# A two-phase ranking: queries of all tokens first, choices and gate tables second

## Chip, core and metric

One core of one Trainium2 chip. The time is that of one execution of the program on the device, in microseconds (us). Engines: PE is TensorE (PEld its weight loads), DVE VectorE, ACT ScalarE, POOL GpSimd, SP the engine that issues most DMAs.

## What is computed

One layer over 128 context and 512 latent tokens: modulation, differential attention and Fourier mixing, a merge, and then the part that matters here, a product-key retrieval over 128 x 128 experts:

```python
q = (hf @ w_query).reshape(T, N_PEER_HEADS, 2, PEER_KEY_DIM // 2)
s = jnp.einsum('thpk,hpnk->thpn', q, sub_keys)
s1, i1 = lax.top_k(s[:, :, 0], PEER_TOPK)
s2, i2 = lax.top_k(s[:, :, 1], PEER_TOPK)
cand = (s1[..., :, None] + s2[..., None, :]).reshape(T, N_PEER_HEADS, PEER_TOPK * PEER_TOPK)
...
top_s, pos = lax.top_k(cand, PEER_TOPK)
idx = jnp.take_along_axis(cand_idx, pos, axis=-1)
g = jax.nn.softmax(top_s.astype(jnp.float32), axis=-1).astype(h.dtype)
...
    a = jax.nn.gelu(jnp.einsum('tkd,td->tk', expert_u[ix], hx), approximate=False)
    return jnp.einsum('tk,tkd->td', gx * a, expert_v[ix])
```

There are 640 tokens, 8 heads, two key halves of 128 keys, and 16 choices for each head.

## The kernel before

The 640 tokens are five blocks of 128. Every engine runs a program written out by hand; semaphores alone tie them together, and each engine takes its instructions in order. The order of PSUM banks comes from a list of jobs (`_phase2_jobs`, L94), of which job number i waits until the engine that empties bank i - 4 has done so.

After the attention the **merge** (L1570) makes ten outputs of eight four-pass f32 products with 512 columns. VectorE adds the residual and makes h2 (`make_h2`, L1061); ScalarE squares (L735). Then the five blocks of h2 are turned by TensorE and copied to h2T by ScalarE (L746).

The **ranking** goes block by block in the order 1, 2, 3, 4, 0. For each block and each of four groups g of two heads TensorE makes four 128 x 128 query tiles of eight f32 products (`query`, L1588), ScalarE copies them (L768), TensorE multiplies them by the keys (`score`, L1600) and VectorE finds the best 16 keys of each half (`key_tops`, L1099 to 1119) and the best 16 pairs (`pair_tops`, L1126 to 1151). Then `select` (L1153 to 1188) turns ranks into key numbers by one-hot products, and `gate_weights` makes the softmax weights.

Three blocks (n = 1, 2, 3 of the order) get **dense gates**: for each token, a 128 x 128 table of gates over all experts. A quad is four tokens, and a block has 32. TensorE makes differences of chosen column numbers (`differences`, L1625), ScalarE turns them into one-hot rows by a square and a Relu (`one_hot`, L753 and L756), VectorE makes the other factor (`gate_rows`, L1208), GpSimd does so for each fourth quad (L509), TensorE multiplies the two (`dense_gates`, L1648), and ScalarE copies the result to gbuf (L762). Gates of block n are made while block n + 1 of the order is queried and ranked: in TensorE's loop two query steps lie between quads, and VectorE's `ranking` takes quads by shares within its steps. SP writes gbuf to a table in DRAM in halves of a block (L399). Blocks 4 and 0 are left to sparse rows: GpSimd fetches expert rows by index (L489), VectorE multiplies them.

The **expert loop** goes over 128 groups of experts, two in an iteration. TensorE makes scores with rounded (f32r) products of high and low parts (`products3`, L1677 to 1679), ScalarE applies Gelu, VectorE multiplies by the gates that SP reloads (gate_in) and makes the low part C_lo (L1260), and TensorE sums over V. VectorE does four sparse rows beside each. Ahead of its first iteration VectorE clears the accumulators (L1325) and waits for h2 of block 4, which goes through DRAM (L420).

## Time and profile before

| | us |
|---|---|
| median of 3 runs (lowest, highest) | 1839.8 (1834.8, 1840.1) |
| the profiled execution | 1839.3 |
| its span, first to last instruction | 1837.4 |
| busy: TensorE, VectorE, GpSimd, ScalarE | 1713, 1504, 894, 681 |
| mean granted TensorE clock | 0.972 of full speed |
| moved by DMA | 519 MB |

The page's chain of waits, followed back from the end, is 56% TensorE and 24% VectorE. A line number in a row is that of the kernel before. A busy TensorE is not one at its peak; an idle engine costs nothing unless another waits for it. "arena" and "arena_w" are two large tiles out of which most names are cut, so rows name them and not the parts.

### The profile page before, as it was taken

To read this page: it belongs to the slowest core of one execution; us is meant where nothing else is said; L and a number is where in the kernel's file an instruction comes from. 1 tells how busy PE (TensorE), PEld (TensorE's weight loads), DVE (VectorE), ACT (ScalarE), POOL (GpSimd) and SP (SyncE) were. 2 spreads that over 40 slices of the span, in tenths; PEclk is the share of its full clock that TensorE was granted. 3 is DMA by queue.
4 is the path that set the end of the run, shared out by engine and by line. 5 is a ranking of instruction groups with operands and counts; after the bars stand their busy time and mean duration, and the time that the engine had idled before them with its cause. 6 is when DMAs were issued, how large, how long until landed. Compare 5 with 4: busy or idle time off the path is not lost.

```text
span 1837.4 us, 29856 instructions
## 1 busy us (share of the span) xinstructions
PE 1713.2 (93%) x9910; PEld 1478.5 (80%) x9910; DVE 1504.0 (82%) x3041; ACT 681.2 (37%) x1135; POOL 894.2 (49%) x742
## 2 busy tenths in 40 slices
PE   4999988988999997699999999999999999999994
PEld 2676766457888886599999999999999999999993
DVE  0732266338897989899999999999999999999997
ACT  1212255010677673233333333333333333333331
POOL 1111000000343433477887788788666666666661
PEclk8999989999999998899999999999999999999997
DMA  9455102400065448899999999999999999999993
GB/s 357 164 188 205 47 1 112 186 35 1 19 133 113 106 93 237 320 396 408 403 404 389 407 407 407 402 402 404 406 403 397 405 405 399 397 408 407 404 394 136
DMA packets 253672, 519.34 MB, mean 283 GB/s; under 512 B 113956, under 2 KB 130980, under 8 KB 252454
## 3 DMA queue, kind: packets, MB, share of 16 engines
q1 hardware_dynamic: 178144, 247.43, 38.0%
q0 software_dynamic: 73728, 268.47, 36.9%
q10 hardware_dynamic: 1734, 2.60, 0.4%
q8 instruction: 38, 0.62, 0.1%
q14 instruction: 28, 0.22, 0.0%
HBM read 486.97 MB, written 31.46 MB: 282 GB/s over the span
## 4 chain that ended last, share of the span: by engine, by line
PE 56%; DVE 24%; issue 13%; DMA 4%; ACT 2%; DVEq 1%; POOL 0%; SPq 0%; POOLq 0%; PEldq 0%; ACTq 0%
DVE arena L1285 13%; PE ps L1679 9%; PE ps L1678 9%; PE ps L1677 9%; PE ps L1594 6%; PE ps L1575 4%; PE ps L1648 4%; PE ps L1414 2%; DMA arena_w<-in_w_mod 2%; PE ps L1418 2%; PE ps L1415 2%; PE ps L1512 2%; DMA arena_w<-in_w_in 1%; DVE C_lo L1260 1%; PE ps L1536 1%
## 5 line engine op out<-in xcount | busy, mean ns | idle before, releaser
L1677 PE MATMUL ps<-hT_hi,U_hi 128*128 128x384 f32 x1024 | 344.7, 337 | 11.7 <-DVE U_lo L1230 11.7
L1679 PE MATMUL ps<-hT_hi,U_lo 128*128 128x384 f32 x1024 | 344.6, 337 | 0.0
L1678 PE MATMUL ps<-hT_lo,U_hi 128*128 128x384 f32 x1024 | 344.0, 336 | 0.0
L1677 PE MATMUL ps<-V_hi,C_hi 128*128 128x512 f32 x768 | 300.1, 391 | 17.4 <-DVE C_lo L1260 17.4
L1679 PE MATMUL ps<-V_hi,C_lo 128*128 128x512 f32 x768 | 302.3, 394 | 0.0
L1678 PE MATMUL ps<-V_lo,C_hi 128*128 128x512 f32 x768 | 302.1, 393 | 0.0
L786 ACT CAST V_hi<-V_in 128x1024 fp32r<-128x1024 f32 x128 | 135.1, 1055 | 240.3 <-PE ps L1679 200.8
L823 ACT ACTIVATE act_t<-ps 128x384 f32<-128x384 f32 x128 | 63.0, 493 | 394.7 <-PE ps L1679 360.5
L1677 PEld LDWEIGHTS ps<-hT_hi,U_hi 128*128 128x128 f32 x1024 | 193.1, 189 | 16.8 <-issue 11.9
L489 POOL DMA_INDIRECT arena<-in_expert_v,idxn x128 | 159.1, 1243 | 93.3 <-DVE arena L1285 42.7
L489 POOL DMA_INDIRECT arena<-in_expert_u,idxn x128 | 164.7, 1287 | 81.3 <-issue 32.1
L1678 PEld LDWEIGHTS ps<-hT_lo,U_hi 128*128 128x128 f32 x1024 | 193.1, 189 | 4.9
L509 POOL TENSOR_SCALAR arena<-iota,arena 128x128 f32<-128x128 f32 x96 | 92.4, 974 | 208.6 <-PE ps L1648 128.7
L1679 PEld LDWEIGHTS ps<-hT_hi,U_lo 128*128 128x128 f32 x1024 | 193.0, 188 | 0.0
L1677 PEld LDWEIGHTS ps<-V_hi,C_hi 128*128 128x128 f32 x768 | 144.9, 189 | 45.5 <-DVE C_lo L1260 18.1
L1679 PEld LDWEIGHTS ps<-V_hi,C_lo 128*128 128x128 f32 x768 | 144.8, 189 | 30.6
L1285 DVE SCALAR_TENSOR_TENSOR arena<-arena,dots 128x1024 f32<-128x1024 f32 x128 | 164.9, 1288 | 4.7
L1678 PEld LDWEIGHTS ps<-V_lo,C_hi 128*128 128x128 f32 x768 | 144.8, 189 | 27.9
L1235 DVE TENSOR_TENSOR V_lo<-V_in,V_hi 128x1024 fp32r<-128x1024 f32 x128 | 156.6, 1223 | 11.7 <-ACT V_hi L786 9.1
L1230 DVE TENSOR_TENSOR U_lo<-U_in,U_hi 128x1024 fp32r<-128x1024 f32 x128 | 156.0, 1220 | 2.4 <-ACT U_hi L779 1.3
L1274 DVE SCALAR_TENSOR_TENSOR arena<-arena 128x1024 f32<-128x1024 f32 x128 | 153.6, 1219 | 3.1 <-DMA arena<-h_scratch 3.1
L779 ACT CAST U_hi<-U_in 128x1024 fp32r<-128x1024 f32 x128 | 134.2, 1048 | 39.7 <-DMA U_in<-in_expert_uT 30.5
(255 smaller groups left out, 3230.1 us busy)
## 6 DMA issues: line engine op xcount, KB each, us to landing
U_in<-in_expert_uT SPq DMA_DIRECT2D x128, 512.0 KB
V_in<-in_expert_v SPq DMA_DIRECT2D x128, 512.0 KB
arena_w<-in_w_mod SPq DMA_DIRECT2D x12, 2048.0 KB, 12.3
gates_scratch<-arena_w SPq DMA_DIRECT2D x6, 4096.0 KB, 20.9
gate_in<-gates_scratch SPq DMA_DIRECT2D x128, 192.0 KB
arena_w<-in_w_in SPq DMA_DIRECT2D x4, 2048.0 KB, 8.8
arena_w<-in_w_query SPq DMA_DIRECT2D x1, 7168.0 KB, 21.1
arena_w<-in_w_out SPq DMA_DIRECT2D x2, 2048.0 KB, 8.4
```

Source lines behind the costliest of these rows:

```text
L489: pool.indirect_dma_start(out=rowr[row], out_offset=None, in_=table, in_offset=bass.IndirectOffsetOnAxis(ap=idxn[:, g, row:row + 1], axis= ...
L509: ins = pool.tensor_scalar(rhs1[AIDED][:, t, :], iota[:, :], selT[:, b % 2, 0, at:at + 1], selT[:, b % 2, 1, at:at + 1], ALU.is_equal, ALU ...
L779: act.copy(U_hi[:, r], U_in[:, r]).then_inc(s_uhi, 1)
L786: act.copy(V_hi[:, r], V_in[:, r]).then_inc(s_vhi, 1)
L1230: dve.tensor_tensor(U_lo[:, r], U_in[:, r], U_hi[:, r].bitcast(f32), ALU.subtract).then_inc(s_ulo, 1)
L1235: dve.tensor_tensor(V_lo[:, r], V_in[:, r], V_hi[:, r].bitcast(f32), ALU.subtract).then_inc(s_vlo, 1)
L1274: dve.scalar_tensor_tensor(out=rowr[q], in0=rowr[q], scalar=1.0, in1=h2row[k], op0=ALU.mult, op1=ALU.mult, accum_out=dst).then_inc(s_used, 1)
L1285: dve.scalar_tensor_tensor(out=accS[:, k], in0=rowr[q], scalar=c, in1=accS[:, k], op0=ALU.mult, op1=ALU.add).then_inc(s_used, 1)
L1594: last = nc.tensor.matmul(out[:, j * P:(j + 1) * P], wq[:, k, c:c + P] if k < 7 else wq7[:, c:c + P], h2T[:, k, b * P:(b + 1) * P], start= ...
L1677: nc.tensor.matmul(out, hi, rhi, start=start, stop=False)
L1678: nc.tensor.matmul(out, hi, rlo, start=False, stop=False)
L1679: return nc.tensor.matmul(out, lo, rhi, start=False, stop=stop)
```

## The change

The queries become a phase of their own. All 640 tokens are taken head by head: 32 jobs of one head, one key half and half of the tokens (320 columns), each with eight times three rounded products of high and low parts. The high and low parts of h2 and of the query weights are made by ScalarE and VectorE, in four pieces of the weights. The scores of a head are made between the products of the next head, into four banks. VectorE ranks two (head, block) pairs at a time as they come (`key_tops`), and puts the pair steps of an earlier head pair between them.

In the second phase VectorE runs `choose` five times (the last pair steps, the selection, the weights), with quads of dense gates between the steps; TensorE does nothing but the gates, with four banks for them in place of two. The last half block of the gate table is written in four cuts with a semaphore each. The first U tiles are loaded ahead of the gates, h2 of block 4 stays in memory, the accumulators are cleared by GpSimd, and the final norm's residual goes to a tile of its own (`late`).

```diff
+GROUPS = PH * NBLK // 2
+GCUT = (0, 24, 56, 88, 128)
...
 def _phase2_jobs():
+    order = ["m0", "m1", "m2", "T0", "m3", "T1", ("merge", 4, 0), "T2", ("merge", 4, 1), "T3", "T4"]
...
-    B1, B2 = Banks(_phase1_jobs(), 8), Banks(_phase2_jobs(), 4)
+    B1, B2 = Banks(_phase1_jobs(), 8), Banks(_phase2_jobs(), 8)
...
         def _(sp):
-            sp.dma_start(wq, w_query_v[:, 0:7, :]).then_inc(s_wq, 16)
-            sp.dma_start(wq7, w_query_v[:, 7, :]).then_inc(s_wq7, 16)
-            sp.dma_start(keys, keysT).then_inc(s_keys, 16)
+            sp.dma_start(wq_in[0], w_query_v[:, :, 0:NC]).then_inc(s_wq[0], 16)
...
+            sp.wait_ge(s_score, PH * NBLK)
+            for j in range(2):
+                load_u(j, j)
...
+                    if b < NDEN or half == 0:
+                        sp.dma_start(to, gbuf[:, :, t0:t0 + P // 2]).then_inc(s_gout[half], 16)
+                        continue
+                    for r in range(len(GCUT) - 1):
+                        rows_ = slice(GCUT[r], GCUT[r + 1])
+                        sp.dma_start(to[:, rows_], gbuf[:, rows_, t0:t0 + P // 2]).then_inc(s_gpart[r], 16)
+            sp.wait_ge(s_gout[0], 16 * NDEN)
+            sp.wait_ge(s_gout[1], 16 * (NDEN - 1))
+            sp.wait_ge(s_gpart[0], 16)
             for j in range(2):
                 load_v(j, j)
                 load_gates(j, j)
...
         def _(pool):
             def fetch(table, i, g, count, row, first):
+                if first and row == 2:
+                    pool.wait_ge(s_gq, QUADS * NDEN)
+                if first and row == 3:
+                    pool.wait_ge(s_gate, NBLK)
+                if first and row == 6:
+                    pool.wait_ge(s_gout[0], 16 * NDEN)
+                    pool.wait_ge(s_gout[1], 16 * (NDEN - 1))
+                    pool.wait_ge(s_gpart[2], 16)
...
-            pool.wait_ge(s_fill2, B2.total)
-            for half in range(2):
-                pool.wait_ge(s_gout[half], 16 * NDEN)
             sixteen(expert_u, 0, 0, 0, True)
+            pool.memset(cutout(XO, 2 * D), 0.0).then_inc(s_acc0, 1)
...
         def _(act):
+            for q in range(NDEN * QUADS):
+                b, p = q // QUADS + 1, q % QUADS
+                if b >= 2 and p in (0, HALFQ):
+                    act.wait_ge(s_gout[p // HALFQ], 16 * (b - 1))
+                act.wait_ge(s_gq, q + 1)
+                act.copy(gbuf[:, :, p * QUAD:(p + 1) * QUAD],
+                         ps[:, 2 + q % 4, :].rearrange("p (t n) -> p n t", t=QUAD)).then_inc(s_gev, 1)
+                if q + LR - 1 < NDEN * QUADS:
+                    one_hot(q + LR - 1)
+                if b < NDEN and p == 12:
+                    share_exps(b)
+                if b < NDEN and p == 26:
+                    sel_out(b + 1)
+                if b == NDEN and p in (6, 20):
+                    share_exps(b + (p > 6))
+                if b == NDEN and p in (10, 14):
+                    split_u(p // 14, p // 14, 1)
...
                     act.wait_ge(s_a, n + 1)
+                    if first and j == 0:
+                        act.wait_ge(s_gpart[2], 16)
...
         def _(dve):
-            for n, b in enumerate(ORDER):
-                bd = n if 1 <= n <= NDEN else 0
-                ranking(n, b, bd, (1, 2, 1), (0, 1, 0), (1, 1, 1, 2))
-                gate_weights(n)
+            query_low(1, range(KD))
+            for i in range(GROUPS):
+                key_tops(i, (i % NBLK, i // NBLK - 1) if i >= NBLK else None)
+                for ci, i0 in ((2, 2), (3, 7)):
+                    if 0 <= i - i0 < 4:
+                        query_low(ci, range(2 * (i - i0), 2 * (i - i0) + 2))
+            choose(0, 0, 0, 0, (0, 0))
+            choose(1, 1, 2, 3, (2, 6))
+            choose(2, 2, 2, 3, (2, 6))
+            choose(3, 3, 1, 2, (1, 1))
+            choose(4, 3, 1, 2, (1, 1))
+            split_u(0, 0)
+            split_u(1, 1)
...
-            dve.wait_ge(s_gate, NBLK)
-            dve.wait_ge(s_gq, QUADS * NDEN)
-            dve.memset(cutout(XO, 2 * D), 0.0).then_inc(s_acc0, 1)
-            dve.wait_ge(s_acc0, 1)
             experts(0, False, dot_row(0))
...
         def _(pe):
+            def query(m):
+                h, z_, w = m // 4, m // 2 % 2, m % 2
...
+                if m >= 4:
+                    pe.wait_ge(s_qev, m - 3)
                 for k in range(KD):
...
+                    last = products3(ps[:, 4 + m % 4, 0:HT2], wq_hi[ci][:, k, cols], wq_lo[ci][:, k, cols],
+                                     hT_hi[:, k, tok], hT_lo[:, k, tok], k == 0, k == KD - 1)
+                    step = m % 4 * KD + k
+                    if h and step % 6 == 5 and step < 6 * NBLK:
...
+                        score((h - 1) * NBLK + step // 6)
...
+            selT_fill(1)
+            for q in range(LR - 1):
+                differences(q)
+            for q in range(NDEN * QUADS):
+                dense_gates(q)
+                if q + LR - 1 < NDEN * QUADS:
+                    differences(q + LR - 1)
+                if q % QUADS == 25 and q // QUADS + 1 < NDEN:
+                    selT_fill(q // QUADS + 2)
```

Three places show how instructions move. The first is one group of VectorE's ranking in the first phase, with the pair steps of an earlier head pair (lines of the changed kernel: L1217, 1223, 1226, 1234 and 1240 are key steps; the rest are pair steps).

```order
L1217 MAX arena<-ps 128x8 [waits s_score]
L1217 MAX arena<-ps 128x8
L1174 TENSOR_TENSOR arena<-arena 128x2x16
L1175 TENSOR_TENSOR arena<-arena 128x2x8
L1176 TENSOR_TENSOR arena<-arena 128x2x56
L1223 MATCH_REPLACE arena<-arena,ps 128x128 [waits s_step] x4
L1226 MAX_INDEX arena<-arena,ps 128x8 x4
L1184 MAX arena<-arena 128x8 [waits s_step] x2
L1234 MAX arena<-arena 128x8 [waits s_step] x4
L1189 MATCH_REPLACE arena<-arena 128x80 [waits s_step] x2
L1191 MAX_INDEX arena<-arena 128x8 x2
L1240 MAX_INDEX arena<-arena 128x8 [waits s_step] x4
```

The numbers of key and pair steps are those of before, but no gate rows stand among them any more. The second place is VectorE in the last block of the second phase, the start of the choice n = 3 (L1301 are gate rows, L1184 to 1201 pair steps, L1249 to 1263 the head of the selection, L1268 and 1271 its one-hot products).

```order
L1301 TENSOR_SCALAR arena_w<-iota,arena 128x128 [waits s_gq,s_selT]
L1301 TENSOR_SCALAR arena_w<-iota,arena 128x128 x3
L1184 MAX arena<-arena 128x8 [waits s_step] x2
L1301 TENSOR_SCALAR arena_w<-iota,arena 128x128 [waits s_gq]
...
L1189 MATCH_REPLACE arena<-arena 128x80 [waits s_step] x2
L1191 MAX_INDEX arena<-arena 128x8 x2
L1196 MAX arena<-arena 128x8 [waits s_step] x2
L1201 MAX_INDEX arena<-arena 128x8 [waits s_step] x2
...
L1301 TENSOR_SCALAR rhs_more<-iota,arena 128x128 [waits s_gq,s_selfill,s_step]
...
L1268 TENSOR_TENSOR arena<-arena,places 128x2048
L1271 TENSOR_TENSOR arena<-arena 128x2048 [waits s_step]
```

Gate rows now stand between the steps of a choice, and each waits for an earlier quad's product on TensorE. The third place is SP's queue from the gate table to the loop, in the changed kernel.

```order
L395 DMA U_in<-in_expert_uT 128x1024 [waits s_score]
L416 DMA gates_scratch<-arena_w 128x128x64 [waits s_gev] x5
L420 DMA gates_scratch<-arena_w 128x24x64 [waits s_gev]
L420 DMA gates_scratch<-arena_w 128x32x64 x2
L420 DMA gates_scratch<-arena_w 128x40x64
L399 DMA V_in<-in_expert_v 128x1024 [waits s_gpart0,s_gout1,s_gout0]
L403 DMA gate_in<-gates_scratch 128x384
L395 DMA U_in<-in_expert_uT 128x1024 [waits s_ulo] x2
L434 DMA late<-x_scratch 128x1024 [waits s_gpart3,s_spill,s_gpart2,s_gpart1]
L399 DMA V_in<-in_expert_v 128x1024 [waits s_vlo] x2
```

Before, six whole halves of the table came first, then the first U tiles, and V and gates waited for all of the table; now U stands first, and V and gates are issued after the first of four cuts.

## Rows read from the trace of the kernel before

**Rows 1.** The page's head.
```profile
span 1837.4 us, 29856 instructions
```

**Rows 2.** Busy time by stage: one-block queries, three blocks with gates, tail, expert loop.
```profile
core 0: us, PE busy (x) PEld busy (x) DVE busy (x) ACT busy (x) POOL busy (x), PEclk, DMA share, GB/s
399.70:458.20 58.50, 49.94 (x433) 48.80 (x433) 42.61 (x232) 3.82 (x7) 0.00 (x0) 0.98 0.01 1
458.20:696.10 237.90, 229.09 (x1825) 207.92 (x1826) 206.24 (x998) 167.01 (x306) 92.44 (x96) 0.99 0.41 90
696.10:753.60 57.50, 28.46 (x200) 27.66 (x199) 53.21 (x230) 12.75 (x14) 14.19 (x10) 0.78 0.90 281
753.60:1819.50 1065.90, 1058.10 (x5328) 961.58 (x5328) 1033.12 (x1282) 376.07 (x511) 745.82 (x568) 1.00 1.01 394
```

**Rows 3.** The chain of waits in order of time: start, length, piece.
```profile
319.85 65.68 PE ps L1575 x153
...
394.25 3.63 PE ps L1584 x16
...
407.93 1.13 PE ps L1604 x8
...
750.74 1.14 DVE U_lo L1230
...
753.55 0.79 PE ps L1677
```

**Rows 4.** TensorE's timeline in the loop's first iteration: start, length, instruction.
```profile
760.31 0.39 PE L1679 MATMUL ps<-V_hi,C_lo 128*128 128x512 f32 x1
760.54 0.34 PE L1677 MATMUL ps<-hT_hi,U_hi 128*128 128x384 f32 x1
760.71 0.34 PE L1678 MATMUL ps<-hT_lo,U_hi 128*128 128x384 f32 x1
```

**Rows 5.** VectorE's timeline in the first block's ranking.
```profile
409.10 0.89 DVE L1103 MAX8 arena<-ps 128x8 f32<-128x128 f32 x4 [15.02 <-PE ps L1604]
...
413.85 0.17 DVE L1126 TENSOR_TENSOR arena<-arena 128x32 f32<-128x32 f32 x1
...
440.98 0.17 DVE L1126 TENSOR_TENSOR arena<-arena 128x32 f32<-128x32 f32 x1
...
443.42 0.17 DVE L1157 COPY gsum<-arena 128x8 f32<-128x8 f32 x1
...
457.81 0.29 DVE L1196 TENSOR_TENSOR gates<-arena,gsum 128x128 f32<-128x128 f32 x1
```

**Rows 6.** Groups of instructions, VectorE, 100 to 320 us: the low parts of w_in.
```profile
L938 DVE TENSOR_TENSOR w_lo<-arena_w,w_hi_next 128x512 fp32r<-128x512 f32 x24 | 14.7, 685 | 43.8 <-ACT w_hi_next L589 43.8
```

**Rows 7.** ScalarE's timeline at a pair of quads whose inputs were ready.
```profile
469.51 0.59 ACT L762 COPY arena_w<-ps 128x512 f32<-128x512 f32 x1 [1.00 <-PE ps L1648]
...
470.63 0.63 ACT L756 ACTIVATE arena_w<-arena_w 128x512 f32<-128x512 f32 x1
471.17 0.57 ACT L762 COPY arena_w<-ps 128x512 f32<-128x512 f32 x1
```

**Rows 8.** Timelines: a quad on VectorE, quads on GpSimd, a one-hot product on VectorE.
```profile
518.12 1.11 DVE L1208 TENSOR_SCALAR arena_w<-iota,arena 128x128 f32<-128x128 f32 x4
519.15 2.28 DVE L1176 TENSOR_TENSOR arena<-arena,places 128x2048 bf16<-128x2048 bf16 x1
...
509.91 3.29 POOL L509 TENSOR_SCALAR arena<-iota,arena 128x128 f32<-128x128 f32 x4 [7.53 <-PE ps L1648]
518.77 7.16 POOL L509 TENSOR_SCALAR arena<-iota,arena 128x128 f32<-128x128 f32 x4 [5.58 <-PE ps L1648]
```

**Rows 9.** DMA issues: engine, operation, KB each, median us from issue to landing.
```profile
gates_scratch<-arena_w SPq DMA_DIRECT2D x6, 4096.0 KB, 20.9
...
arena_w<-in_w_query SPq DMA_DIRECT2D x1, 7168.0 KB, 21.1
...
arena<-in_keysT SPq DMA_DIRECT2D x1, 1024.0 KB, 26.6
```

More of the change, by code:

```diff
@@ L94, in _phase2_jobs @@
 def _phase2_jobs():
+    order = ["m0", "m1", "m2", "T0", "m3", "T1", ("merge", 4, 0), "T2", ("merge", 4, 1), "T3", "T4"]
     jobs = []
-    for b in range(NBLK):
-        jobs += [(("merge", b, half), "dve") for half in range(2)]
-    for b in range(NBLK):
-        jobs += [(("h2T", b, half), "act") for half in range(2)]
-    def query(b, g):
-        return [(("query", b, g), "act"), (("score", b, g), "dve")]
-    jobs += query(ORDER[0], 0) + query(ORDER[0], 1)
-    for n, b in enumerate(ORDER):
-        jobs += query(b, 2) + query(b, 3)
-        if n + 1 < NBLK:
-            jobs += query(ORDER[n + 1], 0) + query(ORDER[n + 1], 1)
+    for o in order:
+        if isinstance(o, tuple):
+            jobs.append((o, "dve"))
+        else:
+            kind = "merge" if o[0] == "m" else "h2T"
+            jobs += [((kind, int(o[1]), half), "dve") for half in range(2)]
     return jobs
@@ L228, in program @@
[L228 to L232 removed]
+                for lo in (WO + 16384, CO + 12288) for w in range(2)]
@@ new lines, in _ @@
+            dve.wait_ge(s_bc, 4 * MOD_CH)
+            for half in range(2):
+                merge(0, half)
+            for half in range(2):
+                merge(1, half)
+            make_h2(0)
+            query_low(0, range(0, KD // 2))
+            for half in range(2):
+                merge(2, half)
+            make_h2(1)
+            query_low(0, range(KD // 2, KD))
+            turned_low(0)
+            for half in range(2):
+                merge(3, half)
+            make_h2(2)
@@ L1600, in score @@
-            def score(b, g):
-                out = bank2("score", b, g)
-                pe.wait_ge(s_act2, B2.emptied(B2.pos[("query", b, g)])[1])
-                for j in range(4):
-                    last = nc.tensor.matmul(out[:, j * P:(j + 1) * P], qTq[:, j, :], keys[:, 4 * g + j, :],
-                                            start=True, stop=True)
-                last.then_inc(s_fill2, 1)
-            def whole_query(b, g):
-                for j in range(4):
-                    query(b, g, j)
-                score(b, g)
+            for b in range(3):
+                for half in range(2):
+                    merge(b, half)
```

536 lines of the change are left out of this document (283 added, 253 removed).

## The prediction

> **What bounds the kernel now.** I read the page's head first, then the busy time by stage, then the chain of waits, then the timelines of the engines that the chain names. The span is 1837.4 us [rows 1]; the profiled execution took 1839.3 us with the 1.9 us around it, and the median of the runs shown is 1839.8, so the two can be used for one another. The stages [rows 2] show a kernel with a different limit in each. The expert loop from 753.6 us on keeps TensorE busy for 1058 of 1066 us at a full clock, and the change leaves its work alone. So the time is decided by when the first weighted sum of the loop starts: 753.55 us [rows 3]. Ahead of it lie the merge (to 385.5 us [rows 3]), the queries of the first token block, three blocks in which TensorE does queries and dense gates together (229 of 238 us busy [rows 2]) and a tail of 57 us in which VectorE ranks the last block alone (53 of 57.5 us busy [rows 2]). VectorE is busy for 302 of the 354 us between 399.7 and 753.6. The reader should see that before the change VectorE's ranking runs beside TensorE's queries and ScalarE's gates, and that the transfer of the gate table lies beside the ranking of the last block.
>
> **Merge.** The same ten outputs, 65.7 us, now with the transposed blocks T0 to T2 among them. A block costs 1.8 us (half of the row x16 [rows 3]), so the merge ends at 390.9 and T3 at 392.7. The first query, which waits for nothing else, starts there.
>
> **Queries.** 640 four-pass products become 32 jobs of 8 x 3 products with 320 columns. No row has that width. Two neighbours do [rows 4]: a 512-column rounded product starts 0.23 us after the one before, a 384-column one 0.17. By proportion 320 columns cost 0.145 us; the upper bound is 0.17, if a weight load sets a floor. I take 0.145, since both rows lie on one line through zero. A job is 3.5 us, a head 13.9, and five score pairs at 0.57 (half of 1.13 [rows 3]) make 16.7 us a head. Head 0 has T4 and its evacuation in it (1.8 and 1.5): it ends at 409.9. Two scores of it are ready 6.3 us later, at 416.2.
>
> VectorE then ranks 20 groups of two (block, head) pairs. The key part takes 4.75 us (409.10 to 413.85 [rows 5]), the pair part 2.4 (440.98 to 443.42 [rows 5]). The first five groups have no pair part; with eight low parts of the next weights (0.69 each [rows 6]) they need 29 us, while TensorE needs 33.4 for their ten scores, so they end with TensorE at 449.6. The other 15 need 7.15 each, 107.3, and eight more low parts 5.5: VectorE is the bound, and the phase ends at **562.4**. TensorE alone would be done at 530, so the cheaper products buy nothing here: at 0.17 us the end moves by some 3 us, through the first groups only.
>
> **First choice.** It stands alone: the last pair part (2.4) and the selection with the weights (443.42 to 458.10 [rows 5], 14.7), 17.1 us, in which the other engines wait. To 579.5.
>
> **Second phase.** 96 gate quads. TensorE, without queries, is no longer the bound. ScalarE does three passes for each quad: a copy, a square and a Relu that waits for the square, and where all inputs were ready one round took 1.66 us (469.51 to 471.17 [rows 7]). 96 rounds are 159.4 us; the start costs 4.7 (transposes, a copy, three squares with Relu), and four exponentials, two copies of the selections and two casts of U some 3.8: 167.9. VectorE has a part of it: a quad is 1.1 us [rows 8], a choice 17.1. In the first two blocks it needs 24 x 1.1 + 17.1 = 43.5 us against ScalarE's 53, and hides. The third block has two choices, 60.6 us against 53; four prepared quads (6.6 us) cover most of that, so 1 us is left. GpSimd makes each fourth quad, 3.3 us alone, but 7.2 us where it meets VectorE's one-hot products [rows 8]. ScalarE asks for one each 6.6 us, and 7.2 with 0.9 of TensorE behind it is 1.5 too long. I add 3 us between 0 (it is hidden by the quads in hand) and 13 (eight meetings). The last gates are out at **751.4**, 55 us later than before, when 696.1 began the tail [rows 2].
>
> **Tail.** It loses its cover: no ranking is left, and the accumulator's clearing and the reload of h2, which were on the chain, go away but leave only transfers. The last write of the gate table, 20.9 us before [rows 9], is cut in four on SP's queue. The V, gate and U tiles stand behind it in the same queue; that the queue delivers in order I read from the 7 MB of query weights, landed 21.1 us after issue, and the 1 MB of keys behind it, 26.6 [rows 9]. GpSimd now issues four sparse rows at the last gates and two more behind the third cut, where it used to wait for the whole table. At the loop's 394 GB/s [rows 2] a row is 1.33 us, six are 8.0. The engines are full in either case, so I add them whole; if they slip between, 0. Then V and gates twice and U: 1.97 MB, 5.0 us. A cast, the difference of U, a dot and the low part of C follow: 1.0 and 2.8 (750.74 to 753.55 [rows 3]). 20.9 + 8.0 + 5.0 + 3.8 are 37.7 us. The first sum starts at **789.1**, 35.5 us later than 753.55. The loop then takes what it took. Sum: 1839.3 + 35.5 = **1875 us**.
>
> **What else moves.** SP's queue now loads the query weights in four pieces of 2 MB, a quarter of the 9 MB that it had ahead of the merge; each piece is asked for a head pair or more (33 us) before its use, and 2 MB at 394 GB/s are 5.3 us. The keys stand behind the second piece and are due at 416. The first two U tiles move ahead of the gate table and cost nothing there. ScalarE casts the weights and empties the query banks in the first phase; it was busy for 4 of 58 us in the stage that is most like it [rows 2], so this hides. On GpSimd, the row fetches queue behind its last quad and then behind new waits on the last gates, on the last choice and on the third cut; VectorE's dots wait for them, but C's low part waits longer. TensorE's clock falls to the lower level, 1.2 GHz, when it idles through the first choice, as it did in the tail (granted 0.78 of full speed [rows 2]); its first quads then take twice as long, which the 4.7 us of the start mostly cover.
>
> The memset moves to GpSimd's queue behind 16 row fetches; it delays the next fetch by about VectorE's 1.8 us, which eight rows in hand cover. The spilled x1 is reloaded behind the four cuts, 3 MB or 8 us of transfer that used to lie in the tail; if the loop's second iteration waits for V behind it, up to 5 us more. I take 0 and keep 5 for the range.
>
> **A rule weighed.** The rows show GpSimd's quad going from 3.3 to 7.2 us when VectorE's one-hot product runs through it [rows 8]. The Trainium skill, SBUF — State Buffer, in its rules on the shared port pair, says that this pair is an exclusive lock and that the second to ask is blocked until the first is done. By that rule each of the eight one-hot stretches of the second phase would hold up a quad in full, and the sum would be that of the first rival; with TensorE's lead it is 1875. The trace agrees with the rule as far as 7.2 against 3.3 us goes.
>
> **Rivals.**
> - *GpSimd's quads set the pace.* Each of the eight one-hot stretches stretches a quad, 8 x 1.65 = 13 us in place of my 3: **1885**. For it: every block of before shows such a long quad. Against: TensorE may run a quad ahead of ScalarE, which takes up most of 1.5 us.
> - *The cuts work.* V and gates land right behind the first cut, and only ScalarE's wait for the third cut is left: 88 of 128 rows of 20.9 us, 14.4, with 5 for Gelu, product, cast and low parts. The tail is 19 in place of 38: **1856**. Against: the order of landing in the query weights.
> - *Not slower: interleaving makes the pair parts free.* In the first phase the independent key and pair steps alternate; if a step is long only for its dependence, a paired group costs 4.75, and 15 x 2.4 = 36 us go: **1839**. It decides from about 5 us a group downward. Against: the steps of before already start back to back, 2.4 us without an idle stretch.
>
> **How the numbers follow.** Forecast 0.72 (its own range 1863 to 1886: 0 or 8 us for rows, 0 to 6 for GpSimd, 0 to 5 for the loop's start), GpSimd's pace 0.11, short tail 0.10, free pair parts 0.04, the rest 0.03 on the slow side. The range reaches over the second and third: 1856 to 1892. A measurement of this kernel can tell 0.3%, 5.5 us, from no change. Faster would need the free pair parts and another gain at once, 0.03; within 0.3% 0.03; slower 0.94.
>
> **What would show it.** Right: VectorE nearly without idle from about 450 to 580 and TensorE waiting for it; a round of 1.66 us on ScalarE in the second phase; last gates at 745 to 757; some 30 us or more from there to the first sum, with V's cast waiting for a DMA; the loop's length as before. Wrong: groups well under 7 us, the round well off 1.66, V landing soon after the last gates, or a loop that runs at another pace.

## The result and the profile after

The changed kernel takes 1863.6 us, median of 4 runs (1858.6 to 1865.1), and the kernel before 1840.0 beside it: a ratio of 1.0129, interval 1.0101 to 1.0156, so it is slower by 23.6 us. The profiled execution took 1865.1 us, 25.9 more than that of before [rows 1]. The page's head:

```profile
span 1863.0 us, 28968 instructions
```

Busy time by stage, cut where the prediction has its steps (first query product, end of the groups that TensorE paces, end of the key phase, of the first choice, last gates, first weighted sum):

```profile
core 0: us, PE busy (x) PEld busy (x) DVE busy (x) ACT busy (x) POOL busy (x), PEclk, DMA share, GB/s
388.50:444.70 56.20, 54.64 (x388) 54.39 (x386) 40.30 (x192) 16.94 (x35) 0.54 (x1) 1.00 0.39 141
444.70:554.00 109.30, 81.40 (x553) 78.72 (x552) 109.30 (x772) 12.27 (x27) 0.00 (x0) 0.88 0.03 11
554.00:571.10 17.10, 0.00 (x0) 0.00 (x0) 16.34 (x48) 0.31 (x1) 0.00 (x0) 0.50 0.00 0
571.10:738.10 167.00, 152.18 (x971) 110.89 (x972) 146.21 (x475) 158.34 (x297) 95.12 (x98) 0.97 0.58 127
738.10:777.10 39.00, 7.74 (x45) 7.41 (x43) 5.71 (x9) 6.56 (x9) 7.38 (x9) 0.64 1.02 316
777.10:1842.00 1064.90, 1059.73 (x5328) 962.46 (x5328) 1028.65 (x1279) 377.85 (x509) 746.85 (x568) 1.00 1.01 396
```

Read it beside [rows 2], where one stage has TensorE, VectorE and ScalarE busy together (229, 206 and 167 of 238 us). Now each stage has an engine that is nearly always busy: TensorE in the first groups (54.6 of 56.2), VectorE in the key phase (109.3 of 109.3), VectorE alone in the first choice, ScalarE in the second phase (158.3 of 167.0, with TensorE's 152.2 and VectorE's 146.2 close behind), and after the last gates no engine but the DMAs (share 1.02). The loop is what it was.

| step | forecast, us | measured, us |
|---|---|---|
| first query product | 392.7 | 388.5 |
| scores of the first two pairs ready | 416.2 | 411.7 |
| five groups done | 449.6 | 444.7 |
| end of the key phase | 562.4 | 554.0 |
| end of the first choice | 579.5 | 571.1 |
| last gates | 751.4 | 738.1 |
| first weighted sum | 789.1 | 777.1 |
| from there to the span's end | 1083.8 | 1085.9 |

VectorE's timeline in the key phase, the starts of the last two groups and of the first choice (start, length, instruction):

```profile
540.16 0.87 DVE L1217 MAX8 arena<-ps 128x8 f32<-128x128 f32 x4
...
547.10 0.86 DVE L1217 MAX8 arena<-ps 128x8 f32<-128x128 f32 x4
...
554.04 0.17 DVE L1174 TENSOR_TENSOR arena<-arena 128x32 f32<-128x32 f32 x1
```

A group with pair steps takes 6.94 us, without idle time. ScalarE's timeline in the second phase, one round with all inputs ready:

```profile
581.20 0.57 ACT L833 COPY arena_w<-ps 128x512 f32<-128x512 f32 x1
581.67 0.60 ACT L799 ACTIVATE arena_w<-ps 128x512 f32<-128x512 f32 x1
582.30 0.63 ACT L802 ACTIVATE arena_w<-arena_w 128x512 f32<-128x512 f32 x1
582.84 0.57 ACT L833 COPY arena_w<-ps 128x512 f32<-128x512 f32 x1
```

The round is 1.64 us, as [rows 7] had it (1.66). GpSimd's quads in the third block; the first runs beside the second pass of a one-hot product of VectorE, the second and the last beside both passes of one:

```profile
684.92 3.95 POOL L532 TENSOR_SCALAR arena<-iota,arena 128x128 f32<-128x128 f32 x4 [3.12 <-PE ps L1775]
691.46 6.33 POOL L532 TENSOR_SCALAR arena<-iota,arena 128x128 f32<-128x128 f32 x4 [2.59 <-PE ps L1775]
...
721.33 6.34 POOL L532 TENSOR_SCALAR arena<-iota,arena 128x128 f32<-128x128 f32 x4 [2.57 <-PE ps L1775]
```

The chain of waits from the last gates to the first sum (start, length, piece):

```profile
737.54 0.59 ACT arena_w L833
...
738.15 0.37 SPq L420
...
738.56 3.97 SPq L420
...
742.58 10.29 SPq L420
...
752.91 4.22 SPq L420
...
757.23 12.33 DMA V_in<-in_expert_v
...
769.66 0.04 ACT V_hi L822
...
770.72 1.28 ACT L855
...
772.02 0.50 ACT act_t L855
...
776.59 0.47 DVE C_lo L1362
```

"SPq L420" is SP in the issue of the four cuts. They hold it for 19.0 us, though one write of 4 MB is issued in 0.4 us elsewhere:

```profile
710.21 0.37 SPq L416 DMA_DIRECT2D gates_scratch<-arena_w  x1
738.15 18.98 SPq L420 DMA_DIRECT2D gates_scratch<-arena_w  x4
```

So V is issued behind the last cut, and lands at 769.6. Its cast, the load of Gelu's table (the row "ACT L855"), Gelu, the product, two dots with the difference of U between them, and the low part of C stand behind it, 7.5 us. A second path ends at the same time. The third U tile is issued behind V and lands at 773.1, and its cast is done 0.1 us before VectorE turns to its difference (timelines of ScalarE and VectorE):

```profile
773.13 1.04 ACT L815 CAST U_hi<-U_in 128x1024 fp32r<-128x1024 f32 x1 [0.62 <-DMA U_in<-in_expert_uT]
...
774.23 1.22 DVE L1323 TENSOR_TENSOR U_lo<-U_in,U_hi 128x1024 fp32r<-128x1024 f32 x1
```

So an earlier V alone can gain almost nothing.

### The profile page after: what moved, and what is told of

Its sections match the earlier page's. It is cut to its first block, busy times and chain, and to the rows that moved or that the text cites. A ratio compares the mean times of both kernels' runs of the same rounds, so it can differ in the third digit from the quotient of the medians.

```text
span 1863.0 us, 28968 instructions
## 1 busy us (share of the span) xinstructions
PE 1700.6 (91%) x9398; PEld 1443.7 (77%) x9398; DVE 1521.9 (82%) x3079; ACT 695.7 (37%) x1178; POOL 889.6 (48%) x743
## 4 chain that ended last, share of the span: by engine, by line
PE 46%; DVE 22%; issue 14%; DMA 8%; ACT 6%; SPq 1%; DVEq 1%; POOL 0%; POOLq 0%; ACTq 0%; PEldq 0%
PE ps L1698 10%; PE ps L1697 10%; PE ps L1696 10%; DVE arena L1385 9%; DMA U_in<-in_expert_uT 4%; PE ps L1670 4%; DVE V_lo L1328 3%; ACT arena_w L833 2%; ACT arena_w L799 2%; DMA arena_w<-in_w_mod 2%; PE ps L1511 2%; PE ps L1515 2%; PE ps L1512 2%; PE ps L1609 2%; DMA arena_w<-in_w_in 1%
## 5 line engine op out<-in xcount | busy, mean ns | idle before, releaser
L512 POOL DMA_INDIRECT arena<-in_expert_u,idxn x128 | 176.7, 1380 | 77.7 <-issue 32.0
L855 ACT ACTIVATE act_t<-ps 128x384 f32<-128x384 f32 x128 | 63.0, 493 | 381.4 <-PE ps L1698 369.0
L1696 PEld LDWEIGHTS ps<-V_hi,C_hi 128*128 128x128 f32 x768 | 145.3, 189 | 63.3 <-DVE C_lo L1362 35.8
L512 POOL DMA_INDIRECT rows_mid<-in_expert_u,idxn x64 | 110.9, 1732 | 26.2 <-issue 17.1
```

The lines of the kernel that those rows point to most:

```text
L512: pool.indirect_dma_start(out=rowr[row], out_offset=None, in_=table, in_offset=bass.IndirectOffsetOnAxis(ap=idxn[:, g, row:row + 1], axis= ...
L855: act.activation(act_t[:, j], ps[:, j, 0:TD], ACT.Gelu).then_inc(s_ge, 1)
L1696: nc.tensor.matmul(out, hi, rhi, start=start, stop=False)
```

## The experiments

The kernel before was timed beside them each time (1837.4 to 1839.4 us). For those that touch the tail a common measure is told: the start of the last gate copy, of the first weighted sum and of the fifth Gelu. From the fifth Gelu to the last (the 128th) every kernel that reloads x1 at the loop's start takes 1021.6 us, 8.31 a group, so for these what happens ahead of the fifth Gelu is what counts.

| kernel | last gate copy | first sum | fifth Gelu | last copy to fifth Gelu | median, us |
|---|---|---|---|---|---|
| before | 695.5 | 753.6 | 781.6 | 86.1 | 1840.0 |
| the change | 737.5 | 777.1 | 805.9 | 68.4 | 1863.6 |
| V on its own queue | 740.0 | 780.3 | 807.6 | 67.6 | 1862.7 |
| rows wait | 735.8 | 771.6 | 806.7 | 70.9 | 1865.4 |
| early choice | 710.1 | 749.2 | 778.3 | 68.2 | 1839.0 |
| late reload | 735.7 | 776.9 | 804.9 | 69.1 | 1875.8 |
| no last write | 743.7 | 764.7 | 798.5 | 54.8 | 1857.7 (one run) |
| early choice, late reload, C first | 713.4 | 747.2 | 775.8 | 62.4 | 1846.1 |
| the same, low parts on GpSimd | 708.8 | 743.5 | 771.9 | 63.1 | 1841.8 |
| combined | 711.9 | 737.1 | 781.6 | 69.7 | 1839.7 |
| combined, spread reload | 708.4 | 735.1 | 766.7 | 58.3 | 1832.2 |

**V on its own queue.**

```diff
-            sp.wait_ge(s_gpart[0], 16)
-            for j in range(2):
-                load_v(j, j)
-                load_gates(j, j)
...
+            act.wait_ge(s_gpart[0], 16)
+            for j in range(2):
+                act.dma_start(V_in[:, j], expert_v[j * P:(j + 1) * P, :]).then_inc(s_vin[j], 16)
+                act.dma_start(gate_in[:, j], gates_d[j]).then_inc(s_gin[j], 16)
             act.wait_ge(s_gpart[1], 16)
```

> Edit: the first two V tiles and gate tiles are issued from ScalarE's queue after the first cut of the gate table has landed, in place of SP's queue; nothing else. In the changed kernel the last gates are out at 738.2 us, SP is held in the issue of the four cuts until 757.1, V lands at 769.6 and the first sum is at 777.1. Theory 'queue order' (mine, the tail is made by V standing behind the four cuts): V lands within some 10 us of the last gates, ScalarE's Gelu then waits for the third cut only (88 of 128 rows, 13 to 20 us after the last gates), and with some 5 us of steps behind it the first sum starts at 756 to 764; TensorE sets the loop, so the total falls by 12 to 20 us. Rival 'bytes' (the DMA engines are full from the last gates to the end, and the same bytes must pass): the first sum may come early, but TensorE then waits in the first pairs of the loop and the total falls by less than 5 us.

Measured: 1862.7 us, ratio to before 1.0126 (1.0110 to 1.0143), so nothing was gained. V was issued 8.3 us after the last gates in place of 19.1, and Gelu ran when the third cut had landed, but the first sum started 40.3 us after the last copy. The chain of waits of this run tells why:

```profile
740.61 0.37 SPq L420
...
745.01 13.89 SPq L420
...
763.28 13.00 DMA U_in<-in_expert_uT
776.30 1.05 ACT U_hi L809
...
779.75 0.48 DVE C_lo L1360
780.27 0.79 PE ps L1694
```

The third U tile is issued behind the cuts, lands at 776.3, and VectorE splits it ahead of the low part of C. The step of V was taken out of the chain, and the next one in the same queue took its place. "Queue order" fell as a theory of V alone; the total came out as "bytes" had it, but the first sum was not early, so this run doesn't decide for it. The Trainium skill, DMA: Bandwidth & Descriptors, section "Issuing engines are not separate DMA queues", says that transfers from any issuing engine run on the same 16 DMA engines and that spreading them over issuers saves only the time of issuing; the trace agrees (V's issue came 10.8 us earlier behind the last gates, and no time was saved: 1862.7 against 1863.6 us).

**Rows wait for the table.**

```diff
+                if first and row == 0:
+                    pool.wait_ge(s_gpart[3], 16)
```

> Edit: GpSimd issues its first sparse rows only when the whole gate table has landed; nothing else. Theory 'six rows lie whole in the tail' (my term of 8.0 us): the table lands some 8 us earlier and V with it, the rows then come beside V, and the first sum is 4 to 8 us earlier than 777.1, the total 1856 to 1860. Rival 'rows slip between the small packets of the table': the table lands when it did, the rows come late, VectorE's dots wait for them, and the total is the same or up to 6 us more.

Measured: 1865.4 us (ratio 1.0140, 1.0123 to 1.0157). The cuts held SP for 13.0 us in place of 19.0. ScalarE's cast of V started 23.9 us after the last copy in place of 32.1, 8.2 earlier, and the third U tile landed 7.5 earlier: that is the 8.0 of the forecast. The first sum came 35.8 us after the last copy in place of 39.6, only 3.8 earlier, since VectorE's first two dots now waited for the rows. VectorE's timeline, with its idle time in brackets:

```profile
766.22 1.23 DVE L1376 SCALAR_TENSOR_TENSOR arena<-arena,arena_w 128x1024 f32<-128x1024 f32 x1 [3.03 <-DMA arena<-in_expert_u,idxn]
...
769.85 1.23 DVE L1376 SCALAR_TENSOR_TENSOR arena<-arena,arena_w 128x1024 f32<-128x1024 f32 x1 [1.25 <-DMA arena<-in_expert_u,idxn]
```

Then TensorE waited for the low part of C again. Its timeline:

```profile
771.61 0.80 PE L1698 MATMUL ps<-V_hi,C_hi 128*128 128x512 f32 x1 [27.54 <-DVE C_lo L1364]
...
795.87 0.80 PE L1698 MATMUL ps<-V_hi,C_hi 128*128 128x512 f32 x1 [5.02 <-DVE C_lo L1364]
```

The fifth Gelu is 70.9 us behind the last copy, 2.5 later than in the change. So the rows do hold up V and U by about 8 us, but putting them behind the table only moves the wait. The theory had the transfer right and not the total; the rival had the total and VectorE's wait, but the table didn't land when it did.

**Early choice.** TensorE's scores of heads 6 and 7 go block by block, and VectorE's program becomes:

```diff
-            for i in range(GROUPS):
+            for i in range(GROUPS - NBLK + 1):
                 key_tops(i, (i % NBLK, i // NBLK - 1) if i >= NBLK else None)
...
             choose(0, 0, 0, 0, (0, 0))
-            choose(1, 1, 2, 3, (2, 6))
-            choose(2, 2, 2, 3, (2, 6))
-            choose(3, 3, 1, 2, (1, 1))
-            choose(4, 3, 1, 2, (1, 1))
+            for n in range(1, NDEN + 1):
+                key_tops(15 + n, (n, 2), n, (2, 1))
+                choose(n, n, 1, 3, (2, 5))
             split_u(0, 0)
             split_u(1, 1)
+            key_tops(19, (4, 2))
+            choose(4, 0, 0, 0, (0, 0))
```

> Edit: TensorE makes the scores of the last two heads block by block, so VectorE can choose for the first block after its 16th group of keys in place of its 20th; the other four groups go between the gate quads of the second phase, and the choice of the last block (which has only sparse rows) comes after the last gates; three banks for gates in place of four. The U tiles are loaded in the third gate block. Theory 'idle engines' (the 17 us of the first choice and the last key groups before it leave ScalarE and TensorE without work; the second phase is bound by ScalarE's 1.63 us a quad): the first gates come 27 us earlier, the second phase keeps its 167 us within 4, the last gates are out at 709 to 715 in place of 738.2, the tail keeps its 39 us or loses up to 8 since row fetches come later, and the total is 1829 to 1842. Rival 'VectorE is the bound of the second phase': with about 48 us of its work in each block it falls behind ScalarE's 53, the second phase takes 175 to 185 us, and the total is 1845 to 1855.

Measured: 1839.0 us, ratio to before 1.0009 (0.9997 to 1.0021): nearly the whole loss is made good by the order of the work (the edit also takes one bank from the gates and loads the first U tiles later). Busy time by stage, second phase and tail:

```profile
core 0: us, PE busy (x) PEld busy (x) DVE busy (x) ACT busy (x) POOL busy (x), PEclk, DMA share, GB/s
543.30:710.70 167.40, 154.91 (x990) 114.61 (x989) 154.54 (x606) 157.76 (x295) 93.83 (x100) 0.96 0.61 135
710.70:749.20 38.50, 8.29 (x46) 7.96 (x45) 24.44 (x74) 6.85 (x9) 6.24 (x7) 0.63 1.03 309
```

VectorE now has 154.5 of 167.4 us and ScalarE 157.8: three groups of keys went into the second phase, and from the end of the first choice (541.9) it took 168.8 us in place of 167.1. The last gates are out 27.4 us earlier, of which 3.1 were there at the first score already (405.5 in place of 408.6). The tail kept its length though VectorE chose for the last block in it (24.4 us busy): it is covered again, but nothing gets shorter, since the transfers set it.

**Two products in place of three** in the query jobs:

```diff
-                    last = products3(ps[:, 4 + m % 4, 0:HT2], wq_hi[ci][:, k, cols], wq_lo[ci][:, k, cols],
-                                     hT_hi[:, k, tok], hT_lo[:, k, tok], k == 0, k == KD - 1)
+                    nc.tensor.matmul(ps[:, 4 + m % 4, 0:HT2], wq_hi[ci][:, k, cols], hT_hi[:, k, tok], start=k == 0, stop=False)
+                    last = nc.tensor.matmul(ps[:, 4 + m % 4, 0:HT2], wq_lo[ci][:, k, cols], hT_hi[:, k, tok],
+                                            start=False, stop=k == KD - 1)
```

> Edit: each query product is made of two rounded products in place of three (high by low part of h2 is left out), so TensorE has a third less to do in the key phase; nothing else. Theory 'VectorE is the bound of the key phase': only the wait for the first scores and the first five groups get shorter, and the phase ends 4 to 9 us earlier than 554.0. Rival 'TensorE sets the pace of the key phase': eight heads at 4.7 us less each, 30 us or more earlier.

Measured: 1854.1 us in one run. This run was 3.0 us early at the first query product (385.5 against 388.5). From there the last group of keys starts after 149.1 us in place of 158.6, 9.5 less, of which 4.2 are the shorter wait for the first two scores (19.0 in place of 23.2) and the rest shorter waits in the first six groups; from the seventh group on both take the same. TensorE had 256 products fewer, which are 37 us at the 0.147 us from one to the next in the changed kernel, so TensorE does not set the pace; the size is a little over the 4 to 9 us that were expected.

**Late reload** of x1:

```diff
-            for b in range(NBLK):
-                sp.dma_start(XF[:, b], x1_d[b * P:(b + 1) * P, :]).then_inc(s_xf, 16)
...
             load_gates(NB1 - 1, 1)
+            for b in range(NBLK):
+                sp.dma_start(XF[:, b], x1_d[b * P:(b + 1) * P, :]).then_inc(s_xf, 16)
```

> Edit: the 3.1 MB of spilled x1 and the norm's row are reloaded at the end of the expert loop in place of its start; nothing else. The run with V on its own queue moved no time, though V was issued earlier, and the run with late rows brought the first sum 5.5 us forward and lost it again 20 us later. Theory 'bytes' (the DMA engines are full from the last gates on, and TensorE starts its steady pace when the bytes ahead of it are in): 3.1 MB at about 400 GB/s are 7.8 us, the wait at 797 us goes, and the total falls by 4 to 8 us, to 1855 to 1860. Rival 'order' (only what stands ahead of V in its queue counts, and the reload stands behind): same total within 2 us, or later by the reload at the end.

Measured: 1875.8 us (1.0195, 1.0176 to 1.0215), slower than the change by 12; the rival had named the reload at the end, without a size. At the start nothing was gained (69.1 us to the fifth Gelu against 68.4). At the end VectorE adds x1 of the first finished block while the loop still runs, and that now waits. The chain of waits:

```profile
1815.78 17.50 DMA late<-x_scratch
```

The experiment was badly placed for its question, and it showed a price of its own: VectorE's first addition of x1 starts 42 us ahead of the span's end in the changed kernel (1821.2 us), and the reload has to have landed by then.

**No last write** of the gate table:

```diff
                     if b < NDEN or half == 0:
                         sp.dma_start(to, gbuf[:, :, t0:t0 + P // 2]).then_inc(s_gout[half], 16)
-                        continue
+                    if b != NDEN - 1 or half == 0:
+                        continue
+                    to = gates_d[:, :, b * P + t0:b * P + t0 + P // 2].rearrange("i p t -> p i t")
                     for r in range(len(GCUT) - 1):
```

> Edit: the last half block of the gate table is not written; its place gets the data of the block before, copied 30 us earlier, so 64 of 384 tokens have wrong gates. Everything behind the last gates keeps its waits. Theory 'bytes': the 4 MB in packets of 256 bytes are 18 to 20 us of all DMA engines and lie whole in the tail: from the last gates to the first sum 39 us become 18 to 22, and the total falls by 15 to 20 us, to 1843 to 1848. Rival 'the loop gives it back' (TensorE would wait for the rows and tiles of the first pairs all the same): total lower by less than 8 us.

Measured: 1857.7 us in one run. The first sum comes 20.9 us after the last copy in place of 39.6, so the transfer is 18.7 us of the tail, where the forecast had 20.9. At the fifth Gelu 13.6 of them are left. Another 6.2 were lost ahead of the tail, where the additional write held up ScalarE's copies in the third block:

```profile
720.80 0.58 ACT L839 COPY arena_w<-ps 128x512 f32<-128x512 f32 x1 [10.84 <-DMA gates_scratch<-arena_w]
```

So the measured total is lower by 6 only; the price of the write is read from the tail. The theory's first half came out, and of the rival ("the loop gives it back") 5.1 us.

**Early choice, late reload, C first.** With the early choice and the late reload, the third and fourth U tile are cast and split behind the low part of C in the loop's first iteration:

```diff
-                    if not last:
+                    if not (first or last):
                         split_u(n + 2, j)
                     row(i, 4 * j + 1)
                     dve.wait_ge(s_chi, n + 1)
                     dve.tensor_tensor(C_lo[:, j], act_t[:, j], C_hi[:, j].bitcast(f32), ALU.subtract).then_inc(s_clo, 1)
+                    if first and j:
+                        split_u(n + 2, j)
                     if not (last and j):
                         split_v(n + 1, 1 - j)
+                    if first and j == 0:
+                        split_u(n + 2, j)
```

> Edit: the early choice of the run before, with the reload at the end of the loop, and with the cast and split of the U tiles 2 and 3 behind the low part of C in the first iteration, so the first sum no longer waits for U. In the early choice the last gates were out at 710.7 and the first sum at 749.2, held by the split of the third U tile. Theory 'bytes and order': the first sum starts at 738 to 743, the reload takes 4 to 8 us from the first pairs, and the total is 1822 to 1830, below both kernels. Rival 'VectorE, not DMA, holds the first pairs': total 1832 to 1839.

Measured: 1846.1 us (1.0037, 1.0023 to 1.0051). The start of the loop gained 5.8 us against the early choice (62.4 to the fifth Gelu), the end lost 7.9 by the reload (1029.5 us from the fifth Gelu to the last in place of 1021.6). Both ranges were missed, for a cause that neither names.

**Low parts on GpSimd**, in the kernel of the last experiment:

```diff
+            for ci in (2, 3):
+                for k in range(KD):
+                    pool.wait_ge(s_qhi, KD * ci + k + 1)
+                    pool.tensor_tensor(wq_lo[ci][:, k, :], wq_in[ci][:, k, :], wq_hi[ci][:, k, :].bitcast(f32),
+                                       ALU.subtract).then_inc(s_qlo, 1)
```

> Edit: the kernel of the run beside it, with the low parts of the third and fourth piece of the query weights made by GpSimd in place of VectorE (16 instructions of 0.6 us). Theory 'VectorE is the bound of the key phase': the eight of the fourth piece are worth 4.8 us whole, those of the third piece lie in groups in which TensorE is about as late, 0 to 4.8; the first choice and all behind it come 4 to 9 us earlier, and so does the end. Rival 'VectorE and GpSimd get in each other's way' as the gate quads did (3.3 us became 6.3): VectorE's groups get longer while GpSimd subtracts, and the gain is 0 to 3 us.

Measured: 1841.8 us (1.0015, 1.0003 to 1.0027), against 1846.1 beside it. From the first score to the start of the fifteenth group VectorE took 99.3 us in place of 103.8: 4.5 gained, the lower end of the 4 to 9 that were expected.

**Half of the Relus:**

```diff
+                if q % 2:
+                    act.sem_inc(s_lhs1, 1)
+                else:
+                    act.activation(lhs1[q % LR], lhs1[q % LR], ACT.Relu, bias=1.0, scale=-1.0).then_inc(s_lhs1, 1)
```

> Edit of the changed kernel: every second quad is left without ScalarE's Relu, so its one-hot rows are wrong; all else stays. Theory 'ScalarE sets the pace of the second phase' (three passes, 1.63 us a round): 47 Relus of 0.53 us go, the stretch from the end of the first choice to the last gates falls from 167 us to 142 to 150, where VectorE's 143 us of work come next. Rival 'GpSimd or VectorE set the pace': 160 us or more.

Measured: 1849.1 us in one run; the second phase takes 157.1 us in place of 167.0, between the two ranges. Its first two blocks and its third:

```profile
566.20:668.00 101.80, 93.94 (x678) 77.96 (x679) 93.86 (x330) 91.97 (x174) 60.69 (x68) 0.98 0.59 129
668.00:723.30 55.30, 43.60 (x295) 36.26 (x295) 51.73 (x145) 41.50 (x76) 34.22 (x30) 0.94 0.66 145
```

In the first two blocks 101.8 us are left of 110.8: ScalarE sets the pace there, but TensorE and VectorE (93.9 busy each) stand close behind. The third block, 56.2 us in the change, keeps 55.3: there VectorE, with two choices, is the busiest (51.7), as it is in the change (52.7 of 56.2 us). "ScalarE sets the pace of the second phase" holds for two blocks of three.

**Short quads on GpSimd:**

```diff
-                for t in range(QUAD):
+                for t in range(1 if b > 1 or p > AIDED else QUAD):
```

> Edit of the changed kernel: in GpSimd's quads (all but the first) only one of four tokens is made, so its part takes about 0.8 us in place of 3.2 to 6.3; the other tokens' gates are wrong. Theory (my 3 us): the stretch from the first choice to the last gates falls by 1 to 4 us from 167. Rival 'GpSimd's quads set the pace' (my 13 us): by 8 us or more.

Measured: 1857.9 us in one run; the second phase takes 163.9 us in place of 167.0. so GpSimd's quads cost about 3 us (3.1), and the rival with 13 falls.

**Combined:** the early choice, GpSimd's low parts, C first, and V on ScalarE's queue; the reload is at the loop's start again.

> Edit: the early choice, GpSimd's low parts, C ahead of U in the loop's first iteration, and the first V tiles and gate tiles on ScalarE's queue; the reload of x1 is back at the start of the loop. What the runs showed: from the fifth Gelu on the loop runs at 8.31 us a group in every kernel, so only the time of the fifth Gelu counts; with the reload at the end the last 30 us of the loop lost 8 us, and at the start it cost 1. From the last gates to the fifth Gelu it was 68.4 us in the changed kernel and 63.1 with C ahead of U. Theory 'the tail is a chain of queue order and VectorE's order': last gates at 707 to 714, Gelu waits for the third cut some 24 us later, the first sum follows at 736 to 744, the fifth Gelu at 764 to 772, the total 1824 to 1833, below both kernels. Rival 'the transfers of the tail are the bound whatever their order': the fifth Gelu 62 us or more behind the last gates, the total 1832 to 1838, no better than before.

Measured: 1839.7 us, ratio 0.9998 (0.9985 to 1.0011). The first sum starts 25.2 us after the last copy in place of 39.6, as the cuts allow, and the fifth Gelu is 69.7 us behind it all the same. The chain has one long piece:

```profile
743.15 1.24 DVE U_lo L1346
744.55 22.87 DMA U_in<-in_expert_uT
...
770.97 0.48 DVE C_lo L1383
```

The rival was right here in its mechanism, and its total (1832 to 1838) was close: with the steps in the better order, the transfers are the bound, and a U tile takes 22.9 us to land behind the reload, the rows and two V tiles.

**Spread reload**, in the combined kernel:

```diff
+            for i in range(PAIRS - 9, PAIRS):
+                load_pair(i)
+                b = i - (PAIRS - 9)
+                if b < NBLK:
+                    sp.dma_start(XF[:, b], x1_d[b * P:(b + 1) * P, :]).then_inc(s_xf, 16)
```

> Edit: the combined kernel, with the reload of x1 taken out of the loop's start and spread over five iterations near its end, one block of 512 KB in each. In the combined kernel the first sum started 26 us after the last gates and the fifth Gelu still stood 69.7 us behind them, with TensorE waiting for tiles 22.9 us under way. Theory 'bytes and order together' (moving the reload alone, or the order alone with the reload in place, gains nothing, since either is then hidden by the other): 3.1 MB less in the head are 7.8 us, the fifth Gelu comes 59 to 64 us behind the last gates, the spread reload costs the loop less than 2 us, and the total is 1826 to 1834, below both kernels. Rival 'the bytes of rows and tiles alone fill the head': 66 us or more behind, the total 1836 to 1841.

Measured: 1832.2 us, ratio to before 0.9966 (0.9955 to 0.9977), faster than both kernels. The fifth Gelu stands 58.3 us behind the last copy. TensorE's timeline, its waits in the loop's first 30 us:

```profile
735.12 0.80 PE L1727 MATMUL ps<-V_hi,C_hi 128*128 128x512 f32 x1 [18.38 <-DVE C_lo L1389]
...
743.51 0.45 PE L1727 MATMUL ps<-hT_hi,U_hi 128*128 128x384 f32 x1 [1.30 <-DVE U_lo L1352]
...
749.10 0.50 PE L1727 MATMUL ps<-V_hi,C_hi 128*128 128x512 f32 x1 [1.16 <-DVE C_lo L1389]
...
758.03 0.50 PE L1727 MATMUL ps<-V_hi,C_hi 128*128 128x512 f32 x1 [0.36 <-DVE C_lo L1389]
```

The waits after the first sum are 2.8 us together. The spread reload cost 6.3 us near the end (1027.9 us from the fifth Gelu to the last), not under 2: the loop moves about 400 GB/s there and has little room.

## Why the prediction was right, and where its sizes were off

The direction, the range and the mechanism held: the change puts in sequence what ran side by side, each stage with its own limit, and uncovers the transfer of the table. The size was too large: the forecast was 35.5 us and 23.6 were measured (25.6 in the traces), at the lower edge of the forecast's own range (1863 to 1886), and the last gates at 738.1 lie outside the 745 to 757 that were named as a sign. By its own steps:

- *Merge and first product.* The step came 4.2 us earlier. A block's transposes were taken as half of a row of 3.63 us [rows 3], 1.8; in the changed kernel eight transposes take 0.87 us, at a granted clock of 1.00. The row of before is a stretch behind 7.0 us in which TensorE was idle, and it ran at the lower of the two clock levels (0.53), so it was no price for a merge at full clock. Busy time by stage, before:

```profile
core 0: us, PE busy (x) PEld busy (x) DVE busy (x) ACT busy (x) POOL busy (x), PEclk, DMA share, GB/s
394.20:397.90 3.70, 3.65 (x18) 3.68 (x19) 0.00 (x0) 3.04 (x6) 0.00 (x0) 0.53 0.37 146
```

- *Key phase.* That VectorE paces it, and TensorE the first groups, was right: from 444.7 us on VectorE is without idle time, and a third less work on TensorE brought 9.5 us of 37. The 320-column products start 0.147 us apart, where 0.145 was estimated. The groups were taken at 7.15 us and take 6.94: 3.2 us over 15 groups. With the 4.2 above, 0.7 in the first groups and 0.3 in the low parts, the phase ended 8.4 us early. The rival of free pair parts falls: a group takes 4.35 us without (411.72 to 416.07) and 6.94 with them, so they cost 2.6.
- *First choice.* 17.1 us, as forecast, with TensorE's granted clock at 0.50. The early choice gave back 22.0 us (from 23.6 above the kernel before, timed beside it, to 1.6), so this step and the last groups before it, in which ScalarE waits, are nearly as large as the whole loss.
- *Second phase.* 167.0 us in place of 171.9. The round was 1.64 in place of 1.66 (2 us over the phase), and the last three quads are copies only, where the forecast counted full rounds (3.2 us). The 4 us of waits for VectorE and GpSimd were right: ScalarE is idle for 4.3 us within the phase, all of it in the third block, and short GpSimd quads give back 3.1. The rule weighed there (the Trainium skill, SBUF — State Buffer, in its rules on the shared port pair) would hold up a quad in each of the eight meetings. The trace agrees that quads grow, to 6.34 us, but only four of 24 take over 5 us, and the price was 3.1 us and not the 13 of that rival. That TensorE's lead covers the rest is argued, not shown.
- *Tail.* 39.0 us in place of 37.7. The sum ends at a U tile and four steps behind it, and that path was right: the third U tile lands 35.0 us after the last gates (forecast 33.9), and the steps take 4.0 (3.8). Without the table's write U lands 18.6 us earlier (forecast 20.9), with the rows behind the table 7.5 earlier (forecast 8.0; six rows are issued by 745, not four, and two more behind the third cut). If these two add up, 8.9 are left for V, gates and U, forecast at 5.0; no run shows that term alone. What the sum left out is V's path, on which the first V cast and the load of Gelu's table wait for V in ScalarE's order. That it ends together with U's, and so costs nothing more, is luck.
- *The cuts.* The rival that they work fell, but not by the order of landing that was argued: SP is held in their issue. With V on another queue nothing changed, as the third U tile stood in the same place. They work only where C doesn't stand behind a U tile (25.2 us to the first sum), and that shows in the time only when the reload is gone from there.
- *The loop* was forecast unchanged, with 0 to 5 us for the reload in the range. From the first sum to the fifth Gelu it takes 0.8 us longer than before, and with the reload moved away this is gone; to the span's end it is 2.0 us, of which 1.3 lie behind the last Gelu and stay unexplained.

What stays open: the table's last write costs 13.6 us at the fifth Gelu; whether larger pieces would make it cheaper was not tried.

## What to carry to other kernels

When work is taken from the busiest engine by putting stages one after the other, add up the stages by their own limits: here another 37 us off TensorE's products bought 9.5, and the 17 us in which one engine worked alone, with the groups before them, were nearly the whole loss. Most of it came back by letting the second stage begin as soon as the first of its inputs was ready, with the rest of the first stage between its steps. In a stretch that is full of transfers, an order and an amount hide each other: changing either alone showed no gain, changing both did (58.3 us in place of 68.4), and the reload that was moved away has to be paid where it goes. A price is taken from a row together with the granted clock of its stretch: the transposes that were read at 0.53 cost half of that at 1.00.

## What was not expected of the hardware

- Issuing can hold the engine that issues: four cuts of 4 MB together, in runs of 256 bytes, held SP for 19.0 us (13.0 without the rows beside them), where one write of 4 MB takes 0.4 us to issue with the queue empty.
- GpSimd's subtraction of two 128 x 512 tiles takes 1.29 us, where VectorE's takes 0.69 [rows 6], and putting 16 of them there gained 4.5 us.
- From the fifth Gelu on the loop keeps 8.31 us a group to within 0.1 us over 1021.6 us in every kernel whose reload is at the start, whatever came before it: at full clock TensorE is busy for 1059.7 of 1064.9 us there, with the DMA engines at a share of 1.01.
